# The second layer's attention output projection as plain float32 matmuls instead of split float32r pairs

### What is the reference?

```python
def swa_mixer(q, k, v, q_norm, k_norm, sinks, pos):
    ...
    out = jnp.einsum('bckgqs,bcskd->bcqkgd', p, vb)
    return out.reshape(b, s, SWA_HEADS * SWA_HEAD_DIM)

def reference(...):
    for layer in range(DEPTH):
        ...
            h = rms_norm(x, o_norm[i]) @ o_w_in[i]
            q, k, v = jnp.split(h, odd_points, axis=-1)
            x = x + swa_mixer(q, k, v, o_qnorm[i], o_knorm[i], o_sinks[i], pos) @ o_w_out[i]
        x = x + conv_ffn(x, f_norm[layer], f_w_up[layer], f_conv_w[layer], f_conv_b[layer],
                         f_w_down[layer])
```

### What was edited?

The second layer's projection is built with `split=False`. Its weights are used as loaded (`weights.raw`), the mixed heads are kept in one plain float32 tile `mix`, and each (chunk, block) pair is one float32 matmul of 130 columns in place of two float32r matmuls of 260. ScalarE, GpSimd and VectorE no longer split weights or heads there. The places of raw chunks, which were free once w_lo was made, are now free once the chunk's product is complete, so chunk 4 + i and the FFN's early loads wait for `product`. The first layer's projection (`split=True`, n = 258) issues what it did; `mix` is there two tiles instead of one, and the branch for pairs is gone.

```diff
--- before.py
+++ after.py
@@ -1739,11 +1739,12 @@
 
     AHEAD = 4
 
-    def __init__(self, core, ph, held, w, early):
-        self.w, self.early = w, early
+    def __init__(self, core, ph, held, w, early, split=True):
+        self.w, self.early, self.split = w, early, split
         self.places = core.stage.shape[1] * core.stage.shape[2]
         self.raw = core.stage[:, :, :, :].rearrange("p k r (f s) -> p (k r) f s", f=DC)[:, self.places - self.AHEAD:]
-        self.hi, self.lo = (held.sbuf(n, [P, self.AHEAD, DC, P], F32R) for n in ("w_hi", "w_lo"))
+        if split:
+            self.hi, self.lo = (held.sbuf(n, [P, self.AHEAD, DC, P], F32R) for n in ("w_hi", "w_lo"))
         self.loaded = [ph.sem(f"loaded{i}") for i in range(self.AHEAD)]
         self.hi_done, self.product = ph.sem("w_hi_done"), ph.sem("product")
 
@@ -1751,14 +1752,21 @@
 
     def load(self, sp, c):
         if c >= self.AHEAD:
-            sp.wait_ge(self.lo_done[c % 2], (c - self.AHEAD) // 2 + 1)
+            self.wait_read(sp, c - self.AHEAD)
         sp.dma_start(self.raw[:, c % self.AHEAD], self.w[c]).then_inc(self.loaded[c % self.AHEAD], 16)
+
+    def wait_read(self, eng, c):
+
+        if self.split:
+            eng.wait_ge(self.lo_done[c % 2], c // 2 + 1)
+        else:
+            eng.wait_ge(self.product, c + 1)
 
     def wait_place(self, sp, place):
 
         c = place - self.places + DC
         if c >= DC - self.AHEAD:
-            sp.wait_ge(self.lo_done[c % 2], c // 2 + 1)
+            self.wait_read(sp, c)
 
     def split_ahead(self, pool):
         for c in range(self.early):
@@ -1782,18 +1790,20 @@
 
 
 
-    AHEAD, nc = weights.AHEAD, core.nc
-    paired = 2 * n <= GROUP
+    AHEAD, nc, split = weights.AHEAD, core.nc, weights.split
     with ph:
         blocks = list(blocks)
         wide = len(blocks) * P
-        mix = ph.sbuf("mix", [P, DC, 2, wide], F32R)
-        hi, lo = mix[:, :, 0, :], mix[:, :, 1, :]
+        if split:
+            hi, lo = ph.sbuf("mix_hi", [P, DC, wide], F32R), ph.sbuf("mix_lo", [P, DC, wide], F32R)
+        else:
+            mix = ph.sbuf("mix", [P, DC, wide])
         turned = [ph.psum(f"turned{i}", GROUP) for i in range(4)]
         y = [ph.psum(f"y{i}", GROUP) for i in range(3)]
         turns, hi_done, lo_done = ph.sem("turns"), ph.sem("hi_done"), ph.sem("lo_done")
         squares = SquareSum(core, ph, ph.psum("sum", GROUP), start, n)
-        added, half_added = ph.sem("added"), ph.sem("half_added")
+        added = ph.sem("added")
+        mix_done = lo_done if split else hi_done
         TURNS = 2 * len(blocks)
         at = start - blocks[0] * P
 
@@ -1819,39 +1829,36 @@
                 for t in range(TURNS):
                     act.wait_ge(turns, t + 1)
                     f, s, src = place(t)
-                    act.activation(hi[:, f, s], src, ACT.Copy).then_inc(hi_done, 1)
-                    if t < 2 and weights.early + t < AHEAD:
+                    act.activation((hi if split else mix)[:, f, s], src, ACT.Copy).then_inc(hi_done, 1)
+                    if split and t < 2 and weights.early + t < AHEAD:
                         weights.split_hi(act, weights.early + t)
-                for c in range(weights.early + 2, AHEAD):
+                for c in range(weights.early + 2, AHEAD if split else 0):
                     weights.split_hi(act, c)
                 for c in range(DC):
-                    if c + AHEAD < DC:
+                    if split and c + AHEAD < DC:
                         weights.split_hi(act, c + AHEAD)
                     squares.scalar(act, c, added, c + 1)
 
             @block.gpsimd
             def _(pool):
-                for c in range(weights.early, DC):
+                for c in range(weights.early, DC if split else 0):
                     if c % 2 == 0:
                         weights.split_lo(pool, c)
                 squares.gpsimd(pool)
 
             @block.vector
             def _(dve):
-                for t in range(TURNS):
+                for t in range(TURNS if split else 0):
                     dve.wait_ge(hi_done, t + 1)
                     f, s, src = place(t)
                     dve.tensor_tensor(lo[:, f, s], src, hi[:, f, s].bitcast(F32), ALU.subtract).then_inc(lo_done, 1)
                     if t == 1 and weights.early <= 1:
                         weights.split_lo(dve, 1)
                 for c in range(DC):
-                    if c % 2 == 0 and weights.early <= c + 3 < DC:
+                    if split and c % 2 == 0 and weights.early <= c + 3 < DC:
                         weights.split_lo(dve, c + 3)
                     dve.wait_ge(weights.product, c + 1)
                     x = core.xT[:, c, start:start + n]
-                    if paired:
-                        dve.tensor_tensor(x, y[c % 3][:, n:2 * n], x, ALU.add).then_inc(half_added, 1)
-                        dve.wait_ge(half_added, c + 1)
                     dve.tensor_tensor(x, y[c % 3][:, 0:n], x, ALU.add).then_inc(added, 1)
                     if c:
                         squares.vector(dve, c - 1)
@@ -1862,24 +1869,27 @@
             def _(pe):
                 for t in range(TURNS):
                     if t >= 4:
-                        pe.wait_ge(lo_done, t - 3)
+                        pe.wait_ge(mix_done, t - 3)
                     if block_of(t) == 0 and halo_placed is not None:
                         pe.wait_ge(*halo_placed)
                     for i in range(4):
                         c = 4 * (t % 2) + i
                         ins = pe.transpose(turned[t % 4][:, i * P:(i + 1) * P], mixed(blocks[block_of(t)], c), core.ident[:, :])
                     ins.then_inc(turns, 1)
-                pe.wait_ge(lo_done, TURNS)
+                pe.wait_ge(mix_done, TURNS)
                 for c in range(DC):
-                    pe.wait_ge(weights.lo_done[c % 2], c // 2 + 1)
+                    if split:
+                        pe.wait_ge(weights.lo_done[c % 2], c // 2 + 1)
+                    else:
+                        pe.wait_ge(weights.loaded[c % AHEAD], 16 * (c // AHEAD + 1))
                     if c >= 3:
                         pe.wait_ge(added, c - 2)
                     for f in range(DC):
-                        w_hi, w_lo = weights.hi[:, c % AHEAD, f], weights.lo[:, c % AHEAD, f]
-                        if paired:
-                            ins = paired_matmuls(pe, y[c % 3][:, 0:2 * n].rearrange("p (a s) -> p a s", a=2),
-                                                 w_hi, w_lo, mix[:, f, :, at:at + n], f == 0, f == DC - 1)
+                        if not split:
+                            ins = pe.matmul(y[c % 3][:, 0:n], weights.raw[:, c % AHEAD, f], mix[:, f, at:at + n],
+                                            start=f == 0, stop=f == DC - 1)
                         else:
+                            w_hi, w_lo = weights.hi[:, c % AHEAD, f], weights.lo[:, c % AHEAD, f]
                             ins = split_matmuls(pe, y[c % 3][:, 0:n], w_hi, w_lo, hi[:, f, at:at + n], lo[:, f, at:at + n],
                                                 f == 0, f == DC - 1)
                     ins.then_inc(weights.product, 1)
@@ -2379,7 +2389,7 @@
                         ins.then_inc(k_turns, 1)
 
         out_phase, held = Phase(nc, "window_out"), outer.inner(Phase(nc, "window_out_weights", side="right"))
-        out_weights = OutWeights(core, out_phase, held, t["o_w_out"], 0)
+        out_weights = OutWeights(core, out_phase, held, t["o_w_out"], 0, split=False)
         halo_placed = out_phase.sem("halo_placed")
         with Phase(nc, "window_att") as ph:
             queries = Stack(core, ph, 4, ph.psum("q_bank", GROUP))
```

### Where does the old version spend its time?

One profiled execution on the slowest core, in us unless ns is written; L12 is line 12 of the kernel. 1 busy time (PEld: TensorE's weight loads), 2 busy tenths in 40 slices (PEclk: granted clock), 3 DMA queues, 4 the chain that ended last, 5 costly groups with the idle time before them and its releaser, 6 DMA issues. The chain is left out here.

```text
span 962.2 us, 14564 instructions; the slowest of 8 cores (950.0 to 962.2 us)
## 1 busy us (share of the span) xinstructions
PE 794.8 (83%) x5014; PEld 701.4 (73%) x5014; DVE 729.3 (76%) x1421; ACT 470.9 (49%) x921; POOL 310.5 (32%) x288
## 2 busy tenths in 40 slices
PE   4859967667786886899959999999796965999997
PEld 4859844442464555798949999999775965988986
DVE  4998697879999999532477667666577557999997
ACT  4765446551232222564346555554362642777773
POOL 0544471760000003910251232222278145134432
PEclk9979968987757765899969999999977766788887
DMA  8414302000000000200808544551060234877760
GB/s 237 157 45 106 106 0 71 1 1 0 1 1 0 1 0 1 88 1 1 277 30 283 185 168 176 197 198 56 5 190 9 81 137 170 265 251 238 253 220 22
DMA packets 36343, 101.68 MB, mean 106 GB/s; under 512 B 4656, under 2 KB 14384, under 8 KB 35504
## 3 DMA queue, kind: packets, MB, share of 16 engines
q1 hardware_dynamic: 36272, 100.77, 31.7%
HBM read 100.21 MB, written 0.52 MB: 105 GB/s over the span
## 5 line engine op out<-in xcount | busy, mean ns | idle before, releaser
L2129 POOL TENSOR_TENSOR ffn_down_lo<-stage,ffn_down_hi 128x1024 fp32r<-128x1024 f32 x44 | 108.5, 2467 | 220.3 <-ACT ffn_down_hi L2056 219.8
L2140 DVE TENSOR_TENSOR ffn_gate_lo<-stage,ffn_gate_hi 128x1024 fp32r<-128x1024 f32 x44 | 54.4, 1236 | 53.2 <-ACT ffn_gate_hi L2056 53.2
L650 ACT ACTIVATE latent_att_p<-latent_att_p,latent_att_low 128x896 f32<-128x896 f32 (+2 forms) x17 | 18.5, 1085 | 117.9 <-DVE latent_att_low L641 117.9
L598 PE MATMUL latent_att_scores<-latent_kT,latent_qT 96*128 96x512 f32 (+1 forms) x64 | 48.9, 910 | 31.4 <-DVE latent_att_low L641 31.4
L153 PE MATMUL ffn_gate_psum<-ffn_xn,ffn_gate_hi 128*128 128x258 f32 x176 | 51.6, 293 | 3.9 <-DVE ffn_xn L2166 3.8
L808 DVE TENSOR_SCALAR_CACHE_REDUCE topk_above<-latent_att_rest,latent_att_low_limit 16x768 bf16<-16x768 uint16 (+2 forms) x48 | 52.3, 1130 | 1.7
L2140 DVE TENSOR_TENSOR ffn_up_lo<-stage,ffn_up_hi 128x1024 fp32r<-128x1024 f32 x44 | 53.5, 1216 | 0.0
L911 POOL TENSOR_TENSOR topk_equal<-topk_equal,topk_above 16x768 bf16<-16x768 bf16 (+1 forms) x2 | 4.1, 2070 | 150.3 <-DVE topk_equal L881 150.3
L161 PE MATMUL ffn_gate_psum<-ffn_xn,ffn_gate_hi 128*128 128x260 f32 x176 | 49.6, 312 | 3.4 <-DVE ffn_xn L2166 3.4
L598 PEld LDWEIGHTS latent_att_scores<-latent_kT,latent_qT 96*128 96x128 f32 x64 | 16.1, 278 | 48.3 <-DVE latent_att_low L641 33.6
L154 PE MATMUL ffn_gate_psum<-ffn_xn,ffn_gate_hi 128*128 128x258 f32 x176 | 51.0, 290 | 0.0
(11 more groups left out here) (396 smaller groups left out, 2956.1 us busy)
## 6 DMA issues: line engine op xcount, KB each, us to landing
stage<-in_w_up SPq DMA_DIRECT2D x88, 512.0 KB, 5.7
stage<-in_w_down SPq DMA_DIRECT2D x44, 512.0 KB, 3.6
index_xk<-in_x_keys SPq DMA_DIRECT2D x4, 1024.0 KB, 8.5
global_causal<-in_w_in SPq DMA_DIRECT2D x32, 128.0 KB, 3.1
stage<-in_e_w_out SPq DMA_DIRECT2D x8, 512.0 KB, 6.2
stage<-in_o_w_out SPq DMA_DIRECT2D x8, 512.0 KB, 5.3
stage<-in_o_w_in SPq DMA_DIRECT2D x24, 128.0 KB, 4.8
stage<-in_o_w_in SPq DMA_DIRECT2D x8, 256.0 KB, 8.5
```

Source lines behind the costliest of these rows:

```text
L598: ins = pe.matmul(self.scores[u % self.depth][0:unit.rows, at:at + n], q, k[:, at:at + n], start=i == 0, stop=i == last)
L650: act.activation(p, p, ACT.Exp, bias=self.low[0:unit.rows, row, h:h + 1], scale=-1.0, accum_out=self.sum[0:unit.rows, row, h:h + 1]).then_ ...
L2129: pool.tensor_tensor(lo["down"][:, k % RING["down"]], raw["down"][:, k % RAW], hi["down"][:, k % RING["down"]].bitcast(F32), ALU.subtract) ...
L2140: dve.tensor_tensor(lo[kind][:, r], raw[kind][:, k % RAW], hi[kind][:, r].bitcast(F32), ALU.subtract)\
```

### How fast was the old version?

| | |
|---|---|
| Device time, three runs | 956.35, 957.84, 966.34 us; median 957.84 |
| Profiled execution: span of its slowest core | 962.2 us (cores 950.0 to 962.2) |
| Busy in it: PE, DVE, ACT, POOL | 794.8, 729.3, 470.9, 310.5 us |
| Window attention's last TensorE work ends | about 771.6 us |
| Output projection, transposes to the last matmul | 776.25 to about 801.3 us |
| FFN of layer 1, first work of its engines | 805.4 us |

### What happened to the run time?

Run time stayed within half a per cent, down by 0.48%.

The changed kernel takes 954.55 us (median of 20 runs), the kernel before 957.85 us (20 runs on the same chip). The ratio is 0.9952, with a 95% interval from 0.9936 to 0.9969. All ratios here leave out the executions in which a die ran slow (four of these 20 of the changed kernel, 963.5 to 1000 us), and so they can say more or less than the quotient of two medians, which here is 0.9966. The forecast was 953.7 us, with a range from 950.5 to 959.0.

What follows compares the result with a forecast made beforehand. PE was taken to bound the projection, after an idle start, with core 5 at clock 0.81 setting the time. Gains of 2.4, 1.35 and 0.33 us sum to 4.1, moving 957.84 to 953.7 us; range 950.5 to 959.0.

Steps and rivals of the forecast that it cites:

- Part 1: TensorE's work in the projection: 128 records at 133 ns at clock 0.81, 17.0 us before and after.
- Part 2: Projection's start: without splits ahead of the products, they begin 2.4 us earlier, or 1.8 if ScalarE is late.
- Part 3: Clock in the projection: core 5 starts products at 0.81, its 3.44 us slow stretch goes, saving 1.35 us.
- Part 4: Weight ring: chunk and FFN loads issue later, at cost 0; second down chunk keeps 2.4 us of cover.
- The series rival: In the products, weight load and columns add up to 265 ns per record; slower, 970.3 us; 3 in 100.
- Plain float32 does not raise the clock: The clock stays at 0.50 for the whole product, 27.8 us against 18.7; 964.2 us; 6 in 100.
- clock not recovered: Products start earlier but keep a slow stretch as long as today's; gain 2.7 us, 955.1 us; 2 in 10.
- PE's wait for chunks: In the projection's weight ring, PE waits 0 for chunk loads, at most 1.8 us, once.
- Part 5: Projection's end: one VectorE addition instead of two after the last matmul, gain 0.33 us.
- Full clock on every core: Plain float32 draws die 1's 0.81 up to 1.00, product 15.5 instead of 17.0 us; 952.2 us; 8 in 100.

Runs made afterwards that it cites:

- two kernels that split ahead: Kernel before, pairs kept, GpSimd splitting the first four or two weight chunks whole during the attention; 957.01 us (ratio 0.9985) and 955.67 us (0.9994).
- three executions: Profiled executions of the unaltered changed kernel from three separate measurements; medians 954.55, 954.58 and 952.86 us.
- filled gap: Changed kernel, products held back by two scratch subtractions on VectorE while TensorE makes 12 more, unused transposes; 956.17 us, ratio 0.9985.
- the gap's: Changed kernel with two scratch subtractions of weight chunks on VectorE, which the products wait for while TensorE idles; 957.74 us, ratio 0.999.
- second execution: Changed kernel run again unaltered in its own session, cores 4 and 5 at clock 0.81; 954.58 us, ratio 0.9965.
- first execution: Profiled execution of the changed kernel's first measurement, no core at clock 0.81; median of the runs 954.55 us, ratio 0.9952.
- eight places: Changed kernel with all eight raw weight chunks loaded during the attention into free stage-buffer places; 953.2 us (ratio 0.9944), repeated 951.76 us (0.9948).

### Why the prediction held, and where it did not

The mechanism was right: TensorE's work stays the same size, the start comes nearer, less of the product runs at half the clock, and one addition goes. Several terms had the wrong size, on both sides, and two steps failed, in parts 3 and 4.

- *Part 1.* 128 records and 133 ns at 0.81 are right, before and after. At the full clock the two forms aren't equal: 112 ns against 120 (127 on core 1). The changed kernel gains there about 8 ns on some 115 records, 0.9 us, before its waits for chunks. The prediction had only priced the 0.81 of core 5, and its 108 ns for the narrow row is 112 from the starts themselves. The series rival (265 ns) is out.
- *Part 2.* Right: 6.4 to 3.9 us, 2.5 for 2.4, ended by ScalarE's copy. With the two kernels that split ahead (4.0 and 4.5 us) it is shown to be the weight splits that held the start up.
- *Part 3.* The saving is right in kind and too small for most cores, and one of its steps missed: the products were to start at a clock already raised in the transposes. In the three executions told of above it was on two cores of 24; on the others it rose 1.2 to 2.2 us after the first product. Core 5 at 0.81 so keeps about 1.4 us of slow products of its 3.44, where 0 was forecast, and its product part falls by 0.8 us, not by 1.35. Most cores at the full clock had 5.7 to 6.2 us of slow products and keep 1.2 to 2.2: the filled gap puts the price of such a stretch at 2.5 us, and the changed kernel stands 1.9 us below the gap's (15.7 to 17.6). "Plain float32 does not raise the clock" is out. So is "clock not recovered" as it was priced, with a slow stretch as long as before; but its sign, first products at 0.50 behind the transposes, was there on all but two.
- *Part 4.* This step failed: the down weights were taken to land earlier than they did. By the prediction's working the second chunk was to land 26.05 us after the first transpose (802.3 less 776.25), with 2.4 us of cover. On core 5 of the second execution, at the forecast's own 0.81, it landed after 28.4 us. The landing was put 2.3 us too early; 0.5 us of cover was left there, and GpSimd did not wait. At the full clock the products end sooner and the cover is gone: on core 6 of the first execution the chunk was wanted at 802.06, when GpSimd had done with the first (799.72 + 2.34), and taken at 802.74, 9.8 us after its issue; the third was taken 13.0 us after its issue, 1.4 us late. By core GpSimd waited 1.1 to 3.4 us in that execution. What a lost cover costs was put at nothing, because GpSimd has idle time. The FFN took 0.8, 0.0 and 0.5 us more in the three executions, on the cores on which its clock came back late, and with eight places, where no weight is late, none of 16 cores is of that kind. That points to the late loads, but the length of GpSimd's wait does not sort the cores; by which way late loads would hold the clock down, and whether GpSimd's subtractions beside VectorE have a part in it, isn't shown and stays open. PE's wait for chunks, forecast at 0 with a bound of 1.8 us, was 0 to 0.6 us.
- *Part 5.* Right: 0.33 us (4.26 less 3.93).

By like with like, core 5 at 0.81 gives 2.5 + 0.8 + 0.3 - 0.7 = 2.9 us, where 4.1 was forecast; the cores at the full clock give 2.47 + 2.24 + 0.33 - 0.78 = 4.3 in the first execution. So there was luck in the 953.7 us: the sum was made for a core at 0.81, where it is 1.2 us too high, and moved to a median of executions that have mostly the full clock, where larger terms and missing ones come to about the same. "Full clock on every core" looks true in the first profile and is not: the second execution of the same kernel has die 1 at 0.84. What sets the 0.81 stays open here.

The best version was the one with eight places, 953.2 and 951.76 us.

### What carries over to other kernels?

Splitting float32 operands in front of a matmul is paid twice, in the wait and in the clock that comes back later; so look at what stands between the last matmul of one kind and the first of the next. Transposes in that place were worth 2.5 us of the products' part here. Where plain float32 takes the place of a split pair at this width, the work is no longer, and the release of a weight buffer moves from the split to the product: count the loads queued behind it, and don't take a lost cover for free because the engine that waits has idle time; look at the clock of what follows. Compare two profiles by cores of the same clock before a term is read from them, and more than one execution before a term under 1 us is believed.

### What did the runs show of the hardware?

- A plain float32 product of 130 columns is two records 112 ns apart at clock 1.00, 223 ns for the call. The Trainium skill ("FP8 and Floating Point Precision", TensorE Precision Notes) gives true float32 four passes through the array; an estimate from that, 4 x 130 columns at 2.4 GHz, is 217 ns, and the trace agrees within 3%.
- A float32r product of 260 columns stood 120 ns apart at 1.00 on most cores (127 on some) and 133 at 0.81, where a record of the plain one had 112 and 133. It gains less from the full clock; why stays open, and packing the columns left it at 120.
- Transposes in place of an idle stretch had the clock raised 0.8 to 3.4 us ahead of the products; with the stretch left idle it rose 5.6 to 6.1 us after the first of them.
- In the changed kernel the FFN took 154.7 to 155.5 us on cores whose clock came back to 1.00 after 19.1 us or later, and 152.6 to 154.3 on those with it back after 18.3 us or earlier.
- VectorE's 16x1 addition took 2.11 us beside a GpSimd subtraction and 0.15 us alone.
